# Pooling branch of a hybrid layer: two channel groups side by side on the output partitions

## What was changed

A pair of groups now shares 128 output partitions: the band product of the even group of a pair writes partitions 0 to 63 and that of the odd group 64 to 127, and the two take turns, term by term. ScalarE copies 128 partitions by 256 elements and no longer 64 by 512. The second product of a pair is one matmul over 128 partitions with a 128x128 weight that holds the two 64x64 weights on its diagonal. VectorE clears that weight first, and two DMAs, which wait for this, fill its blocks. The copied tile has four buffers and no longer two.

```diff
-        wp = ar.take([PG, PD])
+        wp = ar.take([PG // 2, P])
-        pT = [ar.take([PG, P]) for _ in range(2)]
+        pT = [ar.take([PG // 2, P]) for _ in range(4)]
...
                 sp.dma_start(band, k_band).then_inc(pool_in, 16)
-                sp.dma_start(wp[0:PD], w_pool.rearrange("g c e -> c g e")).then_inc(pool_in, 16)
+                sp.wait_ge(wp_zeroed, 1)
+                for half in range(2):
+                    sp.dma_start(wp[PD * half:PD * half + PD, :, PD * half:PD * half + PD],
+                                 w_pool.rearrange("(g h) c e -> h c g e", h=2)[half]).then_inc(pool_in, 16)
...
-                pe.wait_ge(pool_in, 48)
+                pe.wait_ge(pool_in, 64)
...
-                        for g in range(PG):
-                            terms = band_terms(t)
+                        terms = band_terms(t)
+                        for pair in range(PG // 2):
                             for n, (s, b) in enumerate(terms):
-                                last = nc.tensor.matmul(bank(t % 2)[0:PD, g * P:(g + 1) * P], pin[:, s, g * PD:(g + 1) * PD],
-                                                        band[:, g * 6 + b, :], start=(n == 0), stop=(n == len(terms) - 1))
+                                for half in range(2):
+                                    g = 2 * pair + half
+                                    last = nc.tensor.matmul(bank(t % 2)[PD * half:PD * half + PD, pair * P:(pair + 1) * P], pin[:, s, g * PD:(g + 1) * PD],
+                                                            band[:, g * 6 + b, :], start=(n == 0), stop=(n == len(terms) - 1))
...
-                        for g in range(PG):
-                            last = nc.tensor.matmul(bank(2 + u % 2)[:, g * PD:(g + 1) * PD], pT[u % 2][0:PD, g, :],
-                                                    wp[0:PD, g, :], start=True, stop=True)
+                        for pair in range(PG // 2):
+                            last = nc.tensor.matmul(bank(2 + u % 2)[:, pair * P:(pair + 1) * P], pT[u % 4][:, pair, :],
+                                                    wp[:, pair, :], start=True, stop=True)
...
-                    if t >= 2:
-                        act.wait_ge(pool_y, t - 1)
-                    nc.scalar.activation(pT[t % 2][0:PD], bank(t % 2)[0:PD].rearrange("p (g t) -> p g t", g=PG),
+                    if t >= 4:
+                        act.wait_ge(pool_y, t - 3)
+                    nc.scalar.activation(pT[t % 4], bank(t % 2)[:, 0:2 * P].rearrange("p (g t) -> p g t", g=PG // 2),
                                          ACT.Copy).then_inc(pool_cp, 1)
...
+                nc.vector.memset(wp, 0.0).then_inc(wp_zeroed, 1)
```

More of the change, by code:

```diff
@@ L602, in program @@
         pool_in, pool_mm, pool_cp, pool_y, pool_out = (sem("pool_in"), sem("pool_mm"), sem("pool_cp"), sem("pool_y"), sem("pool_out"))
+        wp_zeroed = sem("wp_zeroed")
         def band_terms(t):
```

## The computation

```python
POOL_WINDOWS = (2, 4, 8, 16)
POOL_GROUPS = 4
POOL_DIM = 64

def multiscale_pool(u, w_pool, pool_scale):
    ...
    for g, w in enumerate(POOL_WINDOWS):
        lo = np.clip(t - w // 2, 0, T)
        hi = np.clip(t - w // 2 + w, 0, T)
        cnt = (hi - lo).astype(np.float32)
        mean = (csum[:, hi, g] - csum[:, lo, g]) / cnt[None, :, None]
        outs.append(mean - uf[:, :, g])
    pooled = jnp.stack(outs, axis=2)
    y = jnp.einsum('btgc,gce->btge', pooled, w_pool.astype(jnp.float32)).reshape(B, T, POOL_WIDTH)
    return (y * pool_scale.astype(jnp.float32)).astype(u.dtype)
```

## The kernel as it stood

| | |
|---|---|
| median of 3 runs | 1642.18 us (1633.96 to 1644.95) |
| profiled execution, its own time | 1637.78 us |
| its span | 1635.1 us |
| TensorE matmul busy | 1402.5 us, 86% |
| VectorE / ScalarE / GpSimd busy | 620.7 / 298.4 / 165.3 us |
| mean granted TensorE clock | 0.929 of full speed |
| pool block: first band product to last scaling | 504.1 to 537.6 us |
| TensorE matmul busy from 504 to 538 us | 33.10 us |

### Its profile

One profiled execution on the slowest core, in us unless ns is written; L12 is line 12 of the kernel. 1 busy time (PEld: TensorE's weight loads), 2 busy tenths in 40 slices (PEclk: granted clock), 3 DMA queues, 4 the chain that ended last, 5 costly groups with the idle time before them and its releaser, 6 DMA issues. The chain is left out here.

```text
span 1635.1 us, 18513 instructions
## 1 busy us (share of the span) xinstructions
PE 1402.5 (86%) x7443; PEld 1020.0 (62%) x7443; DVE 620.7 (38%) x1357; ACT 298.4 (18%) x677; POOL 165.3 (10%) x161
## 2 busy tenths in 40 slices
PE   6798999999997999966869997029999999999962
PEld 1124555554576788754844443029999999999931
DVE  0232127011110566656932216503434343334437
ACT  0311000023001344442431102000111011111013
POOL 0005000000000111006300001350000000000030
PEclk9998999999998999967989998559999999999976
DMA  9767611101004312001051003665665776877454
GB/s 324 257 244 245 160 39 39 38 1 39 28 1 92 49 21 40 1 21 55 16 201 43 0 0 120 148 221 177 214 212 196 270 284 235 314 262 297 179 195 166
DMA packets 126598, 222.57 MB, mean 136 GB/s; under 512 B 38789, under 2 KB 56853, under 8 KB 126377
## 3 DMA queue, kind: packets, MB, share of 16 engines
q1 hardware_dynamic: 114047, 182.56, 34.2%
q0 software_dynamic: 11024, 34.03, 5.7%
q10 hardware_dynamic: 1440, 4.78, 0.8%
HBM read 191.32 MB, written 32.96 MB: 137 GB/s over the span
## 5 line engine op out<-in xcount | busy, mean ns | idle before, releaser
L1643 PE MATMUL ps<-sb 128*128 128x128 f32 (+10 forms) x2048 | 284.9, 300 | 1.9 <-ACT sb L1731 1.9
L1643 PEld LDWEIGHTS ps<-sb 128*128 128x128 f32 x2048 | 280.6, 191 | 2.9 <-ACT sb L1731 2.2
L487 PE MATMUL ps<-sb 128*128 128x512 f32 (+1 forms) x576 | 189.2, 491 | 1.9 <-PEq L316 1.9
L490 PE MATMUL ps<-sb 128*128 128x384 f32 (+1 forms) x576 | 173.1, 461 | 0.0
L487 PEld LDWEIGHTS ps<-sb 128*128 128x128 f32 x576 | 95.3, 192 | 96.4 <-issue 95.9
L490 PEld LDWEIGHTS ps<-sb 128*128 128x128 f32 x576 | 108.6, 189 | 63.2
L1650 PE MATMUL ps<-sb 128*128 128x128 f32 (+10 forms) x1024 | 143.5, 300 | 1.2 <-DVE sb L1793 0.9
L1650 PEld LDWEIGHTS ps<-sb 128*128 128x128 f32 x1024 | 139.3, 190 | 2.6 <-DVE sb L1793 2.2
L1231 PE MATMUL ps<-sb 128*128 128x512 f32 x288 | 126.4, 596 | 0.0
L211 PE MATMUL ps<-sb 128*2 128x512 f32 x192 | 89.2, 622 | 24.6 <-DMA sb<-in_w_ada 16.2
L1788 DVE TENSOR_SCALAR sb<-sb 128x128 f32<-128x128 f32 (+10 forms) x64 | 15.7, 245 | 230.3 <-ACT sb L1742 230.3
(11 more groups left out here) (266 smaller groups left out, 1626.6 us busy)
## 6 DMA issues: line engine op xcount, KB each, us to landing
sb<-in_w_down SPq DMA_DIRECT2D x32, 1024.0 KB, 10.8
sb<-in_w_gate SPq DMA_DIRECT2D x15, 2048.0 KB, 11.4
sb<-in_w_up SPq DMA_DIRECT2D x15, 2048.0 KB, 16.4
sb<-in_w_ada SPq DMA_DIRECT2D x12, 2048.0 KB, 8.0
sb<-in_w_in SPq DMA_DIRECT2D x7, 1536.0 KB, 7.9
slot_y<-sb POOLq DMA_DIRECT2D x18, 512.0 KB, 14.1
slot_y<-sb SPq DMA_DIRECT2D x16, 512.0 KB, 5.2
sb<-mod_rows SPq DMA_DIRECT2D x6, 1024.0 KB, 9.5
```

What stands on the lines that cost most here:

```text
L487: last = nc.tensor.matmul(bank(i % 8)[0:m, 0:tn], w[:, k, b * m:(b + 1) * m], hT[:, k, t0:t0 + tn], start=(k == 0), stop=(k == KD - 1))
L490: last = nc.tensor.matmul(bank(i % 8)[:, 0:m], hT[:, k, t0:t0 + P], w[:, k, 0:m], start=(k == 0), stop=(k == KD - 1))
L1643: last = nc.tensor.matmul(bank(f % 2)[:, n * CHUNK:n * CHUNK + cols_n], w[:, at:at + P], xT[:, k, 0:cols_n], start=(k == 0), stop=(k == KD ...
```

## A guess before measuring

TensorE was taken to bound the pool block, which stands alone between two meetings of the engines. Savings of 3, 8.3 and 4.3 us sum to 15.6, less 1 for a later start, about 14.5 us: 1628 us, range 1618 to 1641.

## Measured

New time over old: 0.9909, so faster.

| | before | after |
|---|---|---|
| median | 1639.53 us (11 runs, 1633.36 to 1644.95) | 1625.46 us (11 runs, 1617.4 to 1628.72) |
| ratio to before | | 0.9909, 95% interval 0.9894 to 0.9925 |
| span of the profiled execution | 1635.1 us | 1626.0 us |
| records: band products / second products | 184 / 72 | 184 / 36 |

The kernel became 0.9% faster, some 14.9 us (1639.53 x 0.0091; by the interval 12.3 to 17.4).

What follows compares the result with a forecast made beforehand.

Steps and rivals of the forecast that it cites:

- first 40 band records, partly at a low clock: Pool block's first 40 band records: 7.05 us at a partly low clock would take about 4, saving 3 us.
- other 144 band records: Remaining band records of the pool block, 116 ns each: would save half of 16.7 us, 8.3 us.
- second products and what else lies between: Second products in the pool block: 72 records (9.3 us) become 36 at 139 ns (5.0 us), saving 4.3 us.
- later start through memset and extra DMA: Start of the pool block: waiting for the memset and the added DMA may delay it by up to 1 us.
- That TensorE bounds the block: Pool block: TensorE sets its length, with ScalarE's 0.59 us copy lying beneath its records.
- That the saving reaches the end: After the pool block: attention starts on TensorE only when the block ends, so its saving should reach the end.
- The open step: Band products on two halves of the output columns run together, sharing neither array columns nor output partitions; no row showed it.
- The alternative: Band products: the halves run one after the other, only the second product gains, about 1639 us; chance one in four.
- the bare weight load at each switch: Band products: each switch of half exposes a weight load, adding 184 x 0.11 = 20 us, less 4, giving 1658 us.

## Looking back

### Why the prediction was right

Predicted were 1628 us, a gain of about 14.5; measured were 1625.46 us and a gain of 14.9. The main cause of the 14.9 us (ratio 0.9909, 0.9894 to 0.9925) is that band products on different halves of the output columns run at the same time. They account for 10.4 of the 13.81 us by which the block shrank in the traces; the halved number of second products gives the rest. The 24 band records of a middle tile take 1.46 us and not 2.78, a factor of 1.90, while each record still lasts 272 ns. Giving the kernel before the new order alone, all on the same 64 partitions, left it at 2.77 us a tile and a ratio of 1.0002. Keeping both halves but putting twelve records of one half in a row brought the tile back to 2.38 us and the ratio to 0.9954.

By terms, predicted and measured between the two traces:

| term | predicted | measured |
|---|---|---|
| first 40 band records, partly at a low clock | 3 us | 6.98 - 4.47 = 2.51 us |
| other 144 band records | 8.3 us | 16.81 - 8.91 = 7.90 us |
| second products and what else lies between | 4.3 us | 10.00 - 6.58 = 3.42 us |
| later start through memset and extra DMA | up to -1 us | 9.23 - 9.25 = -0.02 us |
| sum | about 14.5 us | 13.81 us in the block; 14.9 by the times |

(The 16.81 us are five tiles of 2.78, one of 1.90 and one of 1.01 us; the 8.91 are five of 1.46, one of 1.02 and one of 0.59. The third row is the rest of the block behind the first 40 records, to attention's first transpose.)

Step by step. That TensorE bounds the block, with ScalarE's copy hidden, held: after the first 40 records its matmuls are busy for 14.71 of 15.49 us, as for 26.03 of 26.81 before, and the 0.8 us left is the meeting ahead of attention. The two extra buffers for the copied tile were not tried by themselves, but there was hardly a wait for them to remove: in the middle tiles of both traces TensorE's loads stood idle for only 0.17 us ahead of a second product. That the saving reaches the end held: what follows the block took 1097.2 us in both traces. The open step, that the halves run together, was an expectation with no row behind it and is now shown. The alternative, halves one after the other and about 1639 us, which had one chance in four, did not occur; nor did the bare weight load at each switch with 1658 us.

Three terms were somewhat large: with 15.6 us together they measured 13.83. The 1 us set aside for a later start was not needed, and that it makes up for more than half of this is luck. The 2.5 us between 1628 and 1625.46 lie in the starting point: 1628 was counted from the median of the first three runs (1642.18 us), and from that of eleven (1639.53 us) the same sum gives 1625.0.

The first 40 records were granted half clock for the whole 4.47 us (0.50, against a mean of 0.64 over the 6.98 us before), so the early records got less than half off: fewer ran after the clock had risen. This term depends on when the clock rises in an execution: with six records of one half in a row the same 40 took 3.96 us (506.56 to 510.52), for there it rose among them (0.50 until 508.50, 0.79 from there to 510.52). The second product was priced by the busy time of a 128x128 matmul, which says nothing of the time until the next product can begin: 4 records take 0.65 us from their start to that of the next band product, as against 1.03 for 8. Why 4, each with twice the columns, hold TensorE for more than half as long is not shown. With four second products a tile put back, the stretch from the first band product to attention grew by 3.41 us, the same amount seen from the other side. The timed runs cannot separate that from nothing, but cutting the second product into eight moved the ratio from 0.9909 to 1.0013, and even the shortest four of its ten executions to 0.9976 or more, so it does lie on the path.

The Trainium skill's page "TensorE: Matmul & The Clock Gate" says in "Part 3: Packing small matmuls — row/col tiling" that matmuls at different tile positions run concurrently in the same array, the column position being given by the partition where the output starts. The traces agree, with the factor 1.90 for two halves.

### What to carry to other kernels

Where a matmul has at most 64 output columns and a neighbour is independent of it, try writing their results to different halves of the partitions: here, with float32 and 128 moving columns, it gave a factor of 1.90 on that stretch, and a copy over 128 partitions of half the length came with it. Keep the partners near each other in the queue: turn by turn was best in the traces, runs of four records cost nearly nothing (1.07 us for 16 records against 1.02), runs of twelve most of the gain (2.38 us for 24 against 1.46). Judge such a change by the pace of a burst and the number of records under way, not by the mean of one record, and look at the block's length on both sides of it, for 1% of a whole is easily buried by a stretch ahead that differs by 4.7 us from one execution to the next.

### What the runs showed of the hardware that was not expected

The rows fit a TensorE that starts products of the free half ahead of queued ones of the busy half, but only some way down. With twelve records of one half in a row, a tile that runs from 513.37 to 515.75 us begins and ends with three matmul records in 50 ns, as in the kernel before, and has six only in its middle (the first count in a line):

```profile
514.10:514.15 0.05, 0.05 (x3) 0.05 (x2) 0.00 (x0) 0.00 (x0) 1.00 0.00 0
514.60:514.65 0.05, 0.05 (x6) 0.05 (x2) 0.00 (x0) 0.00 (x0) 1.00 1.59 328
515.30:515.35 0.05, 0.05 (x3) 0.05 (x2) 0.00 (x0) 0.00 (x0) 1.00 0.00 0
```

Against turn by turn, in pieces of 0.109 us (2.61 us for 24 band loads before), a tile lost (1.07 - 1.02)/0.109 = 0.5 pieces with four records in a row, (1.74 - 1.46)/0.109 = 2.6 with six, (1.51 - 1.02)/0.109 = 4.5 with eight, and (2.38 - 1.46)/0.109 = 8.4 with twelve. All four are within 0.2 of the length of the run less 3.5, so, as an estimate from these rows, the other half can start three to four records early. That is the measured pattern. The records do not name their half, so the order of starts is inferred from the pace, and what in the engine sets the bound was not tried.

The Trainium skill's page "TensorE: Matmul & The Clock Gate" says in Part 3, under "What overlaps and what doesn't", that matmuls start and end strictly in the order of the program. The run with six in a row is hard to fit to that for the start: with strict order only the neighbours at a switch would overlap, for which 2.4 us a tile were expected, and 1.74 were measured.

And the low clock can outlast steady work: with eight second products a tile, in the one execution that was traced, TensorE was busy for all of 25.24 us behind the first 40 records and granted half its clock (0.50) throughout, where the changed kernel had the full clock (1.00) after 4.47 us. What made the difference was not tried.
